# First loads, first head, differential heads and out-projection of a two-layer encoder kernel put in another order

### What is the reference?

```python
for i in range(DEPTH):                                   # DEPTH = 2
    h = _rms_norm(x, mix_norm_g[i])
    x = x + (neighborhood_attention(...) if i % 2 == 0 else differential_attention(...))
    h = _rms_norm(x, ffn_norm_g[i])
    x = x + hierarchical_moe(h, ...)

# differential attention, one block of queries
s = einsum('bhcqd,bhckd->bhcqk', qb, k) * scale + bias   # c: the two halves of a head
p = softmax(s, axis=-1)
a = p[:, :, 0] - lam * p[:, :, 1]
o = einsum('bhqk,bhkd->bqhd', a, v)
o = _rms_norm(o, subln_g) * (1.0 - lambda_init)
return o.reshape(b, t, d) @ w_o
```

### What was edited?

Five things are changed. (1) **First loads.** SP's order becomes: first tile of x, the identity alone, the gain (which ACT issued before), second tile of x, first half of chunk 0, the other tiles, the second half, chunks 1 and 2, and only then the rest of the constants and the parameters. ACT loads its table at once, and rounds the first half of the weights between tiles; DVE likewise; PE starts projecting the first token tile after two transposed tiles, where it transposed all four. The router loads and the scalar work on the parameters move into chunk 1. (2) **First head.** In chunk 5 PE transposes q and k of the first head (banks 6 and 7) between the two halves, and makes its first scores before the last two token tiles; POOL waits for a new semaphore `qk_copied` (chunks 0 to 3 copied). (3) **Differential heads.** `o_first` moves from before the scores of tile 2 to behind the mix that follows them; the transposed probabilities use bank 1 alone, and the product with v banks 7 and 6 in turn. (4) **Out-projection.** The first four head pairs of `oT` are split in one piece each on ACT (`o_half_high`, in step 6) and DVE (`o_half_low`, in step 7), and the first half of chunk 6 is rounded (`w_high`, `w_low`) in step 7, into free `ring` slots; PE runs that half chunk right after the last head, in banks 2 to 5, and in layer 1 transposes the last head between its token tiles. (5) **Expert weights.** The gate weights of expert 1, which went into the ring slots now used, are loaded after the first half of chunk 7.

```diff
@@ SP
-            for t in range(TT):
+            def load_x(t):
                 sp.dma_start(x[:, t, :], perm[t * TILE_COLS:(t + 1) * TILE_COLS]).then_inc(x_loaded[t], 16)
-            sp.dma_start(cst[:], const_in).then_inc(const_loaded, 16)
-            load(0, 0, 1, cols(qkv_w[0], 0), KD)
+            load_x(0)
+            sp.dma_start(cst[:, 0:P], const_in[:, 0:P]).then_inc(ident_loaded, 16)
+            sp.dma_start(g_bc[:], mix_g[0].rearrange("(o d) -> o d", o=1).to_broadcast([P, D])).then_inc(gain_loaded, 16)
+            load_x(1)
+            load(0, 0, 1, cols(qkv_w[0], 0), KD, halves=(0,))
...
+            load(0, 0, 1, cols(qkv_w[0], 0), KD, halves=(1,))
+            for s in range(1, 3):
+                load(0, s, qkv_use(0, s, 0), cols(qkv_w[0], s), KD)
+            sp.dma_start(cst[:, P:], const_in[:, P:]).then_inc(const_loaded, 16)
...
-                sp.wait_ge(chunk_done[2], qkv_use(layer, 2, 1))
-                load_units(1, 1, GATE, ring_free=False)
                 sp.wait_ge(oT_ready, PAIRS * (layer + 1))
                 load_units(0, 0, GATE, ring_free=False)
...
                 load_units(1, 1, UP, ring_free=False)
+                sp.wait_ge(half_done, 8 * layer + 8)
+                load_units(1, 1, GATE, ring_free=False)
@@ ACT
+                    if layer == 0 and c == 1:
+                        load_router(0)
+                        act.wait_ge(param_loaded, 16 * N_PARAM)
...
+                    if c == 4:
+                        act.activation(idle, half[:, 0:1], ACT.Exp)
+                        act.wait_ge(bank_read[3], seen.now(bank_read[3]))
+                        act.sem_inc(qk_copied, 1)
+                    if c == 5:
+                        copy_qT(layer, 0, 0, 6)
...
+                        if isinstance(j, int) and j == PAIRS - 2:
+                            o_half_high(0)
+                        if last:
+                            w_high(0, 6, 0)
@@ DVE
+            norm(0, 0)
+            norm(0, 1)
+            hT_low(0, 0)
+            w_low(0, 0, 0)
+            norm(0, 2)
...
                         copy_probs(j, 0)
+                        if last:
+                            o_half_low(0)
                         if not first:
                             outputs(j - 1)
                         copy_probs(j, 1)
+                        if last:
+                            w_low(0, 6, 0)
...
-                            if t == 2 and not first:
-                                o_first(j - 1, 1 - m, second)
                             scores(j, m, t)
...
+                            if t == 2 and not first:
+                                o_first(j - 1, 1 - m, second)
...
+                            if t == 2 and last:
+                                o_half_low(1)
...
                     o_last(PAIRS - 2)
+                    w_low(1, 6, 0)
                     o_first(PAIRS - 1, 1)
@@ PE
+                for t in range(TT):
+                    project_half(layer, 5, 2, 0, t, 0)
...
+                transpose_q(layer, 0, 6)
+                transpose_k(layer, 0, 7)
+                for t in range(2):
+                    project_half(layer, 5, 2, 1, t, 0)
+                pe.wait_ge(qT_ready, PAIRS * layer + 1)
...
+                    scores(0, 0, 0, True)
+                    for t in range(2, TT):
+                        project_half(0, 5, 2, 1, t, 0)
+                    for b in range(4):
+                        wait_read(b)
...
-                        pe.wait_ge(pT_taken[t % 2], j * 2 + (4 * PAIRS + t // 2))
+                        pe.wait_ge(pT_taken[0], j * TT + (4 * PAIRS + t))
...
+                pe.wait_ge(scores_taken, 8 * PAIRS * (layer + 1))
+                for t in range(TT):
+                    if layer == 1 and t == 2:
+                        pe.wait_ge(o_ready, PAIRS)
+                        pe.wait_ge(oT_ready, 2 * PAIRS - 1)
                         transpose_o()
+                    project_half(layer, 6, 0, 0, t, 2, counted=False)
+                for t in range(TT):
+                    project_half(layer, 6, 0, 1, t, 2)
```

253 lines of the change are left out of this document (144 added, 109 removed).

### What does the profiler show before the change?

The page is one execution under the profiler, slowest core; times in us unless marked ns, Lnnn a source line. Parts: engine busy times, 40 slices in busy tenths (PEclk is TensorE's granted clock), DMA queues, the critical chain, the costliest instruction groups (busy, mean ns, idle before and its releaser), DMA issues.

```text
span 1335.5 us, 16845 instructions
## 1 busy us (share of the span) xinstructions
PE 1162.6 (87%) x5788; PEld 934.8 (70%) x5788; DVE 854.7 (64%) x1019; ACT 737.3 (55%) x932; POOL 237.1 (18%) x227
## 2 busy tenths in 40 slices
PE   3999989697799999999399987876895999999991
PEld 2878756486678888887288864554784788888881
DVE  4233156544699888886633208776536988889983
ACT  4233266625287887885333326554342888777870
POOL 4301465001111110010500331221011111111102
PEclk8999989998799999999599999899886999999996
DMA  8614133354599999999423220020643999999965
GB/s 235 217 65 154 67 101 92 115 199 145 177 347 392 392 391 386 381 390 339 137 80 108 81 91 28 28 91 1 228 150 101 335 390 390 390 384 389 387 220 221
DMA packets 131427, 294.32 MB, mean 220 GB/s; under 512 B 14392, under 2 KB 20552, under 8 KB 131376
## 3 DMA queue, kind: packets, MB, share of 16 engines
q1 hardware_dynamic: 113264, 253.04, 52.8%
q10 hardware_dynamic: 11072, 23.26, 4.5%
q0 software_dynamic: 7040, 17.34, 4.0%
HBM read 278.37 MB, written 23.62 MB: 226 GB/s over the span
## 4 chain that ended last, share of the span: by engine, by line
PE 79%; DVE 8%; issue 5%; DMA 3%; ACT 2%; POOL 1%; SPq 0%; DVEq 0%; POOLq 0%; ACTq 0%
PE psum L1889 26%; PE psum L1591 25%; PE psum L1914 12%; PE psum L1874 2%; DVE h L1290 2%; PE psum L1674 1%; PE psum L1702 1%; PE psum L1610 1%; PE psum L1779 1%; PE psum L1686 1%; PE psum L1617 1%; DVE h L1282 1%; PE psum L1897 1%; PE psum L1571 1%; DMA cst<-in_constants 1%
## 5 line engine op out<-in xcount | busy, mean ns | idle before, releaser
L1591 PE MATMUL psum<-work_rounded,h_rounded 128*128 128x512 f32 x512 | 202.8, 396 | 13.4 <-DVE ring_rounded L1130 13.4
L1591 PE MATMUL psum<-work_rounded,hT_rounded 128*128 128x512 f32 x512 | 202.9, 396 | 5.0 <-DVE ring_rounded L1130 4.9
L1889 PE MATMUL psum<-ring_rounded,work_rounded 128*128 128x512 f32 x512 | 200.9, 392 | 0.0
L1130 DVE TENSOR_TENSOR ring_rounded<-ring,work_rounded 128x2048 fp32r<-128x2048 f32 x32 | 73.2, 2292 | 140.6 <-ACT work_rounded L793 140.6
L1914 PE MATMUL psum<-down_hi_rounded,work_rounded 128*128 128x512 f32 x480 | 156.0, 395 | 0.0
L1362 DVE TENSOR_TENSOR ring_rounded<-ring,down_hi_rounded 128x2048 fp32r<-128x2048 f32 x60 | 134.8, 2289 | 31.2 <-ACT down_hi_rounded L1008 31.2
L1591 PE MATMUL psum<-ring_rounded,hT_rounded 128*128 128x512 f32 x384 | 150.9, 393 | 0.0
L1362 DVE TENSOR_TENSOR ring_rounded<-ring,h_rounded 128x2048 fp32r<-128x2048 f32 x64 | 143.7, 2288 | 0.7 <-ACT h_rounded L1008 0.7
L1362 DVE TENSOR_TENSOR ring_rounded<-ring,hT_rounded 128x2048 fp32r<-128x2048 f32 x64 | 143.8, 2286 | 0.0
L793 ACT ACTIVATE work_rounded<-ring 128x2048 fp32r<-128x2048 f32 x32 | 61.0, 1912 | 125.9 <-PE psum L1591 122.3
L1591 PEld LDWEIGHTS psum<-work_rounded,h_rounded 128*128 128x128 f32 x512 | 98.0, 191 | 34.6 <-issue 14.0
(11 more groups left out here) (185 smaller groups left out, 2026.1 us busy)
## 6 DMA issues: line engine op xcount, KB each, us to landing
ring<-in_moe_w_gate SPq DMA_DIRECT2D x64, 1024.0 KB, 11.5
ring<-in_moe_w_up SPq DMA_DIRECT2D x64, 1024.0 KB, 13.5
ring<-in_moe_w_down SPq DMA_DIRECT2D x64, 1024.0 KB, 13.5
y_rows<-work ACTq DMA_DIRECT2D x32, 512.0 KB, 6.9
ring<-in_na_w_qkv SPq DMA_DIRECT2D x12, 1024.0 KB, 10.2
ring<-in_diff_w_qkv SPq DMA_DIRECT2D x12, 1024.0 KB, 7.9
ring<-in_na_w_o SPq DMA_DIRECT2D x4, 1024.0 KB, 6.1
h_rows<-h ACTq DMA_DIRECT2D x8, 512.0 KB, 5.1
```

The lines of the kernel that those rows point to most:

```text
L1130: dve.tensor_tensor(rounded(half_chunk(layer, s, b)), half_chunk(layer, s, b), read_rounded(w_hi[:, b]), ALU.subtract).then_inc(w_split, 1)
L1591: ins = pe.matmul(bank(b0 + t), rounded(l), rounded(r[:, k, :]), start=b == 0 and k == 0 and n == 0, stop=b == 1 and k == 3 and n == 2)
L1889: ins = pe.matmul(bank(to), rounded(l[:, k, :]), rounded(r), start=k == 0 and n == 0, stop=k == KD - 1 and n == 2)
```

### What were the times without the change?

| | |
|---|---|
| Time, median of 3 runs | 1339.35 us (1338.07 to 1340.65) |
| The profiled execution's own time | 1337.45 us |
| Its span, first to last instruction | 1335.5 us |
| Mean granted TensorE clock | 0.939 |
| PE busy | 1162.6 us (87%) |
| DVE busy | 854.7 us (64%) |
| ACT busy | 737.3 us (55%) |
| POOL busy | 237.1 us (18%) |
| Chain of work that ended last: share of PE, DVE, issue, DMA | 79%, 8%, 5%, 3% |

### Did it help?

Run time went down by 3.7%.

| | before | changed |
|---|---|---|
| Time, median of 4 runs | 1338.71 us (1336.37 to 1340.65) | 1290.21 us (1286.21 to 1292.03) |
| Ratio, with 95% interval | | 0.9634 (0.9606 to 0.9662) |
| The profiled execution's own time | 1337.45 us | 1290.71 us |
| Its span | 1335.5 us | 1288.9 us |
| Mean granted TensorE clock | 0.939 | 0.950 |

The change makes the kernel 48.5 us faster by the medians and 46.6 us by the spans of the two profiled executions. The forecast was 42.3 us. PE's busy time fell by 9.1 us although its matmuls are the same, so a part of the gain is the same work done at a higher clock (0.950 for 0.939 in the mean).

A forecast was written before the change was run, and what follows sets the result against it. PE was taken to set the time in the projections, so only its waits could shrink. Terms 8.5 + 5.3 + 5.0 + 9.0 + 3.2 + 11.3 = 42.3 us off 1337.45 gave 1295.2, 1297 us against the median; range 1286 to 1310.

The forecast's parts named there:

- likeliest case: Whole run: the forecast of 1297 us, with its own range of 1288 to 1302 and a chance of 0.55.
- Start: Start of layer 0: first weight half lands earlier, PE projects from 18.3 us; 8.5 us off, range 6 to 10.5.
- First heads: After chunk 5: first head prepared earlier, DVE's second score tile comes sooner; 5.3 us (layer 0) and 5.0 us (layer 1).
- Steps: Differential steps of layer 1: moving `o_first` back shortens six steps by 1.5 us each; 9.0 us, range 3 to 14.
- Last head of layer 0: End of layer 0's heads: PE goes on at once into chunk 6; 3.2 us, range -1 to 6.5.
- Last head of layer 1: End of layer 1's heads: shorter wait from the last step's first mix to chunk 6; 11.3 us, range 9 to 13.
- Gate weights: Expert 1's gate weights, loaded later: used only behind the routing; cost 0, bound 1 us.
- (a): Layer 1's steps: DVE waits for k and scores instead of v, six steps give nothing; 1306 us, chance 0.12.
- (b): Last heads: pieces delay layer 0's steps by 8.4 us against 7.2 gained, layer 1's tail at 9; 1304 us, chance 0.12.
- (c): Chunk 1: ACT waits for late parameters and PE runs out of free banks; 6 us, 1303 us, chance 0.06.
- (d): Start: clock stays at half for all 48 matmuls, 37 more than counted; 7.5 us, 1304 us, chance 0.07.
- (e): Layer 1's steps: one bank makes PE wait for ACT's copies, 23 us a step for 16.5; 1352 us, chance 0.03.

The follow-up runs named there:

- e11: The changed kernel with the loads of x tiles 2 and 3 put ahead of the weights again; 1291.05 us.
- e4: The changed kernel with q and k of the first head scaled, turned and copied only behind chunk 5, in both layers; 1296.84 us.
- e3: The changed kernel with `o_first` back ahead of tile 2's scores, plus 16 needless PE transposes per step from the third on, before the long mix's transposes; 1298.27 us.
- e7: The changed kernel with layer 0's rounding and subtraction of half of oT and of the first weight half put behind the last head; 1295.46 us.
- e8: The changed kernel with layer 1's rounding and subtraction of half of oT and of the first weight half put behind the last head; 1301.42 us.
- e1: The changed kernel with `o_first` put back ahead of the scores of tile 2, everything else staying changed; 1304.52 us.
- e2: The kernel before with one edit alone, `o_first` moved behind the mix of tile 1; 1324.36 us.
- e10: The changed kernel with needless transposes of the identity on PE while it waits at the start; 1290.78 us.
- e13: The changed kernel with k's copy behind the long mix, layer 0's weight subtraction behind the last probability copies, needless transposes at start and in routing pauses; 1275.95 us.

### Why was the prediction right, and where it was off?

The forecast of 1297 us lies 6.8 us above the measured 1290.2 us, which is inside the range of 1286 to 1310 and inside the likeliest case's own 1288 to 1302. All six places gained, and nearly by the amounts in the sum. In two of them, the steps and the last head of layer 0, a part of the mechanism was not as described. The sum was 4.3 us short of the 46.6 us between the two traces (the medians differ by 1.9 us more, within the spread of the runs). Most of that lies in the start (2.2 us), the steps (1.4 us) and the last head of layer 1 (0.6 us).

- **Start, 8.5 forecast, 10.7 measured.** The term mis-sized is the landing of the weight half and what follows it: 16.98 in place of 18.3 us (1.3 us), two groups of transposes at 0.88 in place of 1.1 us (0.4), and 0.4 that I took off from 8.9 to 8.5 for tiles 3 and 4, which cost nothing. e11 confirms that the half's landing decides when PE starts. What moved aside stayed hidden: ACT waited 2.25 us in chunk 1 for scalars and had room for it.
- **First heads, 5.3 and 5.0 forecast, 5.5 and 4.5 measured.** The sizes are near. DVE had its second score tile 1.9 and 2.8 us after the chunk's end, for 1.3 and 2.4 forecast; in layer 0 another 0.95 us was gained behind that tile, which the forecast did not have. And e4 shows that the early preparation carries 6.6 us of the 10.1 and that 3.4 us come with the change in another way, of which layer 1's 1.9 us are the two banks and the clock that holds; the forecast had only "now at full clock" for it.
- **Steps, 9.0 forecast, 10.35 measured.** The forecast of 1.4 to 1.5 us per step is the order itself (1.27 to 1.35 by e3), and the clock's further part, named as possible and not counted, came true: 2.01 us per period, 12.1 us in six. What failed is the place of the clock's loss. The period is 14.0 us, not 15.0, and in exchange step 0, which I had left out as untouched, got 1.74 us longer (14.61 for 12.87 us). Two stretches of step 0 of the changed kernel:

```profile
783.00:785.00 2.00, 1.61 (x5) 0.30 (x4) 1.96 (x5) 1.67 (x5) 1.06 (x2) 0.63 0.00 0
785.00:787.00 2.00, 0.41 (x2) 0.41 (x3) 1.97 (x2) 0.00 (x0) 0.99 (x1) 0.50 0.00 0
```

  Before, the clock had fallen ahead of this step, among the transposes and scores at the chunk's end, and was back for the step's pauses. Two stretches of the kernel before:

```profile
799.00:801.00 2.00, 1.71 (x5) 0.31 (x5) 0.23 (x1) 0.00 (x0) 1.69 (x2) 0.66 0.00 0
801.00:803.00 2.00, 2.00 (x8) 1.21 (x8) 1.31 (x4) 1.04 (x3) 0.36 (x1) 0.50 0.00 0
```

  Now that the boundary is short, it falls inside step 0, whose pauses for DVE are the same as before.
- **Last head of layer 0, 3.2 forecast, 3.45 measured.** The size is luck. The forecast let the heads end 4.5 us late at full clock. Against the kernel before they end 5.9 us late: the last product starts 3.7 us later and then takes 4.54 us for 2.38, at half clock. I did not see that. In return chunks 6 and 7 together take 2.1 us less, since chunk 6 starts at full clock, where I had credited 0.5 us. 1.3 and 2.1 us stand where the forecast had 2.7 and 0.5, and the two errors cancel. PE waits 2.01 us for DVE just before this product, but the pause alone is not shown as the cause: in e7 the clock fell at the same place after the same pauses as in the kernel before (1.33, 0.34 and 0.61 us), where it had held. The working also has a slip: with the numbers written there the last head would end at 262.9, not 263.4 us.
- **Last head of layer 1, 11.3 forecast, 11.9 measured.** 13.7 us to chunk 6 for 12.55 forecast. DVE's row took 12.6 us for 12.4, as worked out, but PE ended behind it. It left its pause for DVE with a falling clock:

```profile
888.14 0.66 PE L1858 MATMUL psum<-cst,h 128*128 128x128 f32 x4 [2.85 <-DVE h L1347]
...
890.96 2.80 PE L1867 MATMUL psum<-qkv,work 128*128 128x128 f32 x16
```

  So the stretch to chunk 6 gained 10.8 us. Against that, chunk 6 itself starts at full clock, where it lost 1.6 us before, which the forecast did not count: from its start to chunk 7's end are 45.2 us for 46.4.
- **Gate weights, 0 forecast.** The stretch of the experts gained 0.09 and 0 us.

The rivals. (a), that the wait only moves, is refuted by e1 and e2. (b), that the heads pay as much as is gained, has a half to two thirds of its price (4.0 us against e7, 5.9 against the kernel before, of 8.4) and the wrong balance: e7 is 5.7 us slower by the marks. (c) did not occur; ACT's wait in chunk 1 was the 2.25 us. (d) happened for 12 matmuls, which is what the sum had, and not for the 48. (e), one bank of turned probabilities as a brake, did not occur: DVE is busy 12.70 of 14.51 us in the step and PE waits only for DVE in it.

The forecast feared 1 us of DVE's time where `o_half_low` meets POOL's squaring. DVE's `o_half_low` kept its 2.28 us; it was POOL's squaring beside it that took 3.02 us (changed kernel first, then e8, where `o_half_low` stands elsewhere):

```profile
883.63 3.02 POOL L674 TENSOR_TENSOR work<-work 128x512 f32<-128x512 f32 x1 [7.64 <-DVE work L1363]
```
```profile
883.74 1.04 POOL L674 TENSOR_TENSOR work<-work 128x512 f32<-128x512 f32 x1 [7.33 <-DVE work L1361]
```

The Trainium skill, GPSIMD Engine Reference, 1. Specifications, names contention between GpSimd and VectorE for DVE instructions with two SBUF inputs. The trace agrees that the two contend, and here it was POOL that paid; in the long mix of a step, beside POOL's scaling, DVE pays (1.51 us for 0.75, shown above). In both the one that started later paid: the squaring started 0.17 us behind `o_half_low`, which started at 883.46 us, and the long mix at 842.42 us started 0.09 us behind the scaling. The squaring was done at 886.65 us and its reader on DVE began at 888.00 us, so its 2 us cost nothing.

### What carries over to other kernels?

An engine that waits at one instruction while ready work stands behind it is worth a reordering, and the price to compare is what becomes late next: here two such edits took 1.8 us (`o_first`) and 0.8 us (k's copy) of 16 from a step. Work pushed into a busy loop's last steps does delay them, here by 4 to 6 us, and still pays if it removes a longer wait with nothing beside it. Count the pauses of TensorE as well as its work: a pause that is filled or shortened can pay a second time through the clock (it did in e3 and e10, and at the start of e13 it did not), and a saved stretch may only move the place where the clock falls, so compare traces mark by mark before a change of 3 us is called a gain.
